# Attention steps of a head pair in another order: the pair block second, the three-chunk step last of its block

## Chip, cores, metric

The kernel runs on all 8 cores of one Trainium2 chip, as one launch in which every core executes the same program on its own data. Cores 0 to 3 each take one latent sample (1024 tokens) and two context requests (512 tokens); cores 4 to 7 take six context requests each. So every core has 1536 tokens. The metric is the device time of the slowest core, in microseconds (us). Engines are named as in the profile: PE (TensorE), DVE (VectorE), ACT (ScalarE), POOL (GpSimd), SP (SyncE).

## What is computed

Four layers; layers 0 and 2 are attention, 1 and 3 convolution, each followed by an MLP. Only the attention matters here. Latent tokens lie on a 16 x 64 grid and attend to a window of 8 rows by 16 columns with a bias, and to 256 cached context keys; context tokens attend densely to the 256 tokens of their request:

```python
def na_context(h, w_qkv, w_o):
    ...
    s = jnp.einsum('bqhd,bkhd->bhqk', q, k).astype(jnp.float32) * (HEAD_DIM ** -0.5)
    p = jax.nn.softmax(s, axis=-1).astype(v.dtype)
...
def na_latent(h, k_ctx, v_ctx, w_qkv, w_o, rpb):
    ...
    bias = jnp.where(mask, rel, -jnp.inf)
    scale = HEAD_DIM ** -0.5
    s_loc = jnp.einsum('brjqhd,brjkhd->bhrjqk', qg, kb).astype(jnp.float32) * scale + bias[None]
    s_ctx = jnp.einsum('brjqhd,blhd->bhrjql', qg, k_ctx).astype(jnp.float32) * scale
    p = jax.nn.softmax(jnp.concatenate([s_loc, s_ctx], axis=-1), axis=-1).astype(v.dtype)
    o = (jnp.einsum('bhrjqk,brjkhd->brjqhd', p[..., :n_loc], vb)
         + jnp.einsum('bhrjql,blhd->brjqhd', p[..., n_loc:], v_ctx))
```

## The kernel before

An attention layer works through 8 head pairs of two heads. The 1536 tokens of a core are 6 query blocks of 256. Blocks 0 to 3 are the first 1024 tokens, blocks 4 and 5 the two requests at the end. `unit_steps` cuts a block into steps: block 0 to 3 has one step over the cached context ("ctx") and then two or three "own" steps over chunks of 128 keys of its own; blocks 4 and 5 have a single "pair" step. That makes 3, 4, 4, 3, 1 and 1 steps, 16 for a head pair and 128 for the layer. Below, c1 is the ctx step of block 1, o1a, o1b, o1c are its own steps in the order of the kernel before (chunks 1 and 2; chunks 3, 4, 5; chunk 0), and p4, p5 are the pair steps. Step o1c, and o2c of block 2, cover one chunk and are 128 queries wide; the other steps are 512 columns wide.

A step k passes three engines. `scores` multiplies keys by queries on PE (line 1150) into two PSUM banks, 0 and 1 for even k and 2 and 3 for odd k. An own step then has a bias and a gate added by DVE, one instruction for each chunk (line 1514), which moves the sum to SBUF; that empties the banks. ACT takes the exponential (`probs`: line 1339 for own steps, from SBUF; 1345 for ctx and 1348 for pair steps, straight out of the banks, which empties them). `values` multiplies by V and by ones on PE (lines 1178, 1181), accumulating over the steps of a block in PSUM bank 4 or 5, which alternate from block to block (`st["bank"]`). After the last step of a block ACT takes Ln and Exp of the sum (`sums`: 1356, 1361) and DVE multiplies and empties the bank (`finish`: 1522).

The order is written by hand in the loop over odd k in `attention`. One turn of it, named here by s = k mod 16 in its head pair, issues scores of k+1 and k+2, then values of k-2 and k-1, then a piece of the stream: projections for the next head pairs (line 1115), which fill PE while the other engines work. On ACT a turn holds the exponential of the first of k+1, k+2, with a step that is not own before one that is; then the sums of blocks that ended in this turn; then the other exponential. On DVE it holds the biases of k+1 and k+2, then `finish`, then the copies that empty the banks of the stream (1433, 1499). The stream has 9 products of 8 matmul pairs in head pairs 0 to 3, 6 in pairs 4 and 5, 4 in pair 6 (ending at turn s = 11) and 8 output products in pair 7. In pair 7 the blocks come in the order 4, 5, 0, 1, 2, 3. The exponential of step n writes a buffer that values of step n-4 must have read.

POOL loads the bias table of head pair hp+2 after the last bias step of pair hp, casts K and V, and loads weights; SP stores K and V.

Of the kernel before, what the change touches and what calls it, by code (L numbers as in the profile page):

```python
# [101 lines left out]
def chunk_rows(c):  # L102
    out = []
    for rq in range(16):
        rs = row_start(rq)
        if rs <= 2 * c + 1 and rs + 7 >= 2 * c:
            out.append(rq)
    return out
# [168 lines left out]
def unit_steps(blk):  # L277

    if blk >= 4:
        return [("pair", [(kc, kc * 256) for kc in range(2)], 512)]  # L280
    out = [("ctx", [(lc, lc * 256) for lc in range(2)], 512)]
    rows = {c: [r for r in chunk_rows(c) if blk * 4 <= r < blk * 4 + 4] for c in range(8)}
    for chunks in (((0, 1), (2, 3)), ((1, 2), (3, 4, 5), (0,)), ((5, 6 - 2), (3, 6, 7), (2,)), ((4, 5), (6, 7)))[blk]:
        o, ent = 0, []
        for c in chunks:
            ent.append((c, rows[c][0], len(rows[c]), o))
            o += 64 * len(rows[c])
        assert o <= 512
        out.append(("own", ent, o))
    assert sorted(e[0] for st in out[1:] for e in st[1]) == [c for c in range(8) if rows[c]]  # L290
    return out


def make_plan():
    p = Plan()
    at = p.at
# [205 lines left out]
    def attention(l, arriving=None, room=None):  # L502
        i = l // 2
# [46 lines left out]
        def oprod(fch, t, lo=0, hi=8, ctx=None):  # L550
            def evac(b):
                residual("o", l, fch // 4, fch % 4, t, fch, 16, b, ctx, 4)
                if ctx is None:
                    stored = [at["kv_store", p.n["stage"] - 1 - m] for m in range(4)]
                    p.add("act", "squares", "sq_early", (l, fch), at["resid", "o", l, 0, fch, t], stored)
                    at["sq", l, 1, fch, t] = at["sq_early", l, fch]
                    if 0 < fch < 7:
                        p.add("pool", "presum_pool", "presum", (l, 1, fch, t), None, None, None)
            return group("oprod", (l, fch, t), pieces["o", fch // 4], at["att_out", i, 7, 4 * t // 2 + 1], lo, hi, evac)
# [38 lines left out]
        def ada_now():  # L598
            if ("ada", 0) in pieces and pieces["adas"]:
                n, la, ja = pieces["adas"].pop(0)  # L600
                b, freed = p.bank(6, 8)
                p.add("pe", "products", "ada", (la, ja), n, b, freed)
                p.drop_piece(n)
                if p.place[n] == 5 and len(pieces["adas"]) > 2:
                    p.load_piece(5, ("products", p.count["products"]))
                p.freed[b] = p.add("dve", "mods", "mods", (la, ja), b)
                if ja in (3, 9):
                    p.add("dve", "mods", "coef", (la, ja // 6))
        pieces["adas"] = [pieces["ada", m] for m in range(6)] if l == 0 else []

        steps = []
        for hp in range(8):
            for blk in (0, 1, 2, 3, 4, 5) if hp < 7 else (4, 5, 0, 1, 2, 3):
                kinds = unit_steps(blk)
                for m, (kind, ent, width) in enumerate(kinds):
                    steps.append({"hp": hp, "blk": blk, "kind": kind, "ent": ent, "width": width,
                                  "first": m == 0, "last": m == len(kinds) - 1})
# [6 lines left out]
        def scores(k):  # L624
            st = steps[k]
            b = 2 * (k % 2)
            p.add("pe", "products", "scores", (i, k), st, b, (p.freed[b], p.freed[b + 1]))
            if st["kind"] == "own":
                st["z"] = p.turn("z")
                for e in range(len(st["ent"])):  # L630
                    p.freed[b] = p.add("dve", "biased", "biased", (i, k, e), st, b, st["z"])

        def probs(k):
            st = steps[k]
            b = 2 * (k % 2)
            if st["kind"] == "own":
                p.add("act", "probs", "probs", (i, k), st, b, st["z"])
                p.n["z_slot", st["z"]] = ("probs", i, k)
            else:
                p.freed[b] = p.add("act", "probs", "probs", (i, k), st, b, None)  # L640
            p.freed[b + 1] = p.freed[b]

        def values(k):
            st = steps[k]
            p.add("pe", "products", "pv", (i, k), st, p.freed[st["bank"]] if st["first"] else None)

        def sums(k):
            st = steps[k]
            key = (i, st["hp"], st["blk"])
            if ("recip_at", st["bank"]) in p.n:  # L650
                p.n[("recip_before",) + key] = p.n["recip_at", st["bank"]]
            p.n["recip_at", st["bank"]] = ("att_out",) + key
            p.add("act", "recip", "sumln", key, k, st)
            p.add("act", "recip", "recip", (i, st["hp"], st["blk"]), st)

        def finish(k):
            st = steps[k]
            p.freed[st["bank"]] = p.add("dve", "att_out", "att_out", (i, st["hp"], st["blk"]), st)

        def stream_of(hp):  # L660
            out = []
            if hp < 6:
                if hp == 0:
                    out += [proj(1, 1, 1, 6, 8), proj(0, 1, 1, 6, 8), proj(0, 1, 2, 6, 8), proj(1, 1, 2, 6, 8)]
                else:
                    out += [proj(1, hp + 1, 1, 6, 8), proj(0, hp + 1, 1, 6, 8), proj(0, hp + 1, 2, 6, 8),
                            proj(1, hp + 1, 2, 6, 8)]
                out += [vprod(1, blk, 6, 8) for blk in range(3 * hp, 3 * hp + 3)] if hp < 4 else []
                out += [proj(0, hp + 2, 0, 6, 8), proj(1, hp + 2, 0, 6, 8)]
            elif hp == 6:  # L670
                out += [proj(0, 7, 2, 6, 8), proj(1, 7, 2, 6, 8), proj(1, 7, 1, 6, 8), proj(0, 7, 1, 6, 8)]
            return out
# [6 lines left out]
        for k in range(1, 128, 2):  # L679
            hp, s = divmod(k, 16)  # L680
            if s == 1:
                assert not stream
                stream = stream_of(hp)
                done, begin, total = 0, 0, 8 * len(stream)
                span = 16 if hp < 6 else 12
                pos = 0
            if (hp, s) in ((1, 3), (1, 11), (3, 3), (4, 3), (5, 3), (6, 3)):
                ada_now()
            if hp == 7 and s == 5:
                stream = [oprod(fch, 2, 6, 8) for fch in range(8)]  # L690
                begin, span, total, done = 4, 12, 64, 0
            if k < 127:
                scores(k + 1)
                scores(k + 2)
            for n in (k - 2, k - 1):
                if n >= 0:
                    values(n)
            ended = [n for n in (k - 2, k - 1) if n >= 0 and steps[n]["last"]]
            ready = sorted((n for n in (k + 1, k + 2) if n < 128), key=lambda n: steps[n]["kind"] == "own")
            for n in ready[:1]:  # L700
                probs(n)
            for n in ended:
                sums(n)
            for n in ready[1:]:
                probs(n)
            for n in ended:
                finish(n)
            if stream:
                want = min(total, -(-total * (s - begin + 1) // span))
                while done < want:  # L710
                    mm = min(want - done, 8 - pos)
                    stream[0](pos, pos + mm)
                    pos += mm
                    done += mm
                    if pos == 8:
                        stream.pop(0)
                        pos = 0
            if s == 15:
                if hp + 2 < 8:
                    p.add("pool", f"ld_tab{hp % 2}", "tab", (i, hp + 2), at["biased", i, k - 2, 1], by=16)  # L720
                if hp == 3:
                    p.drop_piece(pieces["v", 1])
                if hp % 2 == 0:
                    p.drop_piece(pieces["qk", hp // 2])
# [199 lines left out]
    for l in range(DEPTH):  # L924
        if l % 2 == 0:
            attention(l, ctx0 if l == 0 else None, room)
        else:
            conv(l)
        mlp(l, (2, 0, 1) if l % 2 == 0 else (0, 1, 2))
# [961 lines left out]
```

## Time and profile before

| what | us |
|---|---|
| median of 3 runs | 2391.0 (2389.86 to 2394.23) |
| the profiled execution | 2396.57 |
| its span on the slowest core (core 0) | 2395.0 |
| spans of the 8 cores | 2383.9 to 2395.0 |
| attention steps, first layer | about 100 to 332 |
| attention steps, second layer | about 1265 to 1481 |
| PE busy | 2282.3 (95%) |
| DVE busy | 1502.9 (63%) |
| ACT busy | 1310.4 (55%) |

Shares of the whole span hide that stages differ. In the MLPs PE is busy nearly all the time. The attention steps are short and pass from engine to engine, so they are to be read by head pair and by turn: the idle time of PE, what released it, and what stood in the queue of the releaser. The mean granted TensorE clock was 0.985 to 0.990 of full speed on every core.

### The profile page before, as it was taken

What the parts mean: (1) busy time and instruction counts of PE and PEld (TensorE: products, weight loads), DVE (VectorE), ACT (ScalarE), POOL (GpSimd) and SP (SyncE); (2) the same over time, 40 slices, a digit from 0 to 9 for tenths busy, and PEclk for the clock granted to TensorE, in tenths of its full rate; (3) what the DMA queues carried; (4) which work ended last, traced back from release to release, by engine and by line L of the source; (5) the groups of instructions that cost most, each with busy time, mean ns of one, the idle gap of its engine ahead of it and who ended that gap; (6) DMA issues with size and microseconds to landing.
All of it is one profiled execution on the core that took longest, in us unless ns stands there. A gap on an engine that the chain in (4) does not pass through costs nothing.

```text
span 2395.0 us, 43618 instructions; the slowest of 8 cores (2383.9 to 2395.0 us)
## 1 busy us (share of the span) xinstructions
PE 2282.3 (95%) x15708; PEld 1107.5 (46%) x15708; DVE 1502.9 (63%) x2080; ACT 1310.4 (55%) x2086; POOL 318.9 (13%) x451
## 2 busy tenths in 40 slices
PE   3899899999999999999999998999999999999997
PEld 1355544444445534444445554444444454444443
DVE  1567667778456688779356776787855657632335
ACT  3456777657253577558245677764735346620324
POOL 1211131000002041100011112200000113100000
PEclk9899999999999999999999999999999999999999
DMA  9865518666224207686234451466632330322322
GB/s 198 181 137 132 111 24 159 111 116 108 45 44 83 57 11 121 112 150 106 53 84 111 106 106 28 81 111 109 115 62 41 78 67 19 62 46 52 53 53 106
DMA packets 74219, 212.56 MB, mean 89 GB/s; under 512 B 7436, under 2 KB 13708, under 8 KB 73880
## 3 DMA queue, kind: packets, MB, share of 16 engines
q0 software_dynamic: 49168, 169.30, 40.3%
q1 hardware_dynamic: 24840, 40.46, 5.0%
q8 instruction: 130, 2.13, 0.4%
q14 instruction: 81, 0.66, 0.1%
HBM read 332.73 MB, written 31.48 MB: 152 GB/s over the span
## 4 chain that ended last, share of the span: by engine, by line
PE 85%; DVE 5%; issue 3%; ACT 3%; DMA 3%; POOL 1%; SPq 0%; ACTq 0%; DVEq 0%; another core or an unknown queue 0%; POOLq 0%
PE ps L1066 63%; PE ps L1115 11%; PE ps L1199 3%; PE ps L1150 2%; DVE scr L1514 2%; PE ps L1178 2%; DMA ring<-wall 2%; PE ps L1181 2%; PE ps L1089 1%; DVE big L1609 1%; DMA scr<-big 1%; DVE xTs L1484 0%; SPq L1791 0%; ACT scr L1348 0%; ACT scr L1356 0%
## 5 line engine op out<-in xcount | busy, mean ns | idle before, releaser
L1066 PE MATMUL ps<-hTs,ring 128*128 128x512 bf16 x4160 | 908.7, 380 | 7.3 <-ACT hTs L1419 7.3
L1066 PE MATMUL ps<-big,ring 128*128 128x512 bf16 x3072 | 667.0, 379 | 0.0
L1066 PEld LDWEIGHTS ps<-hTs,ring 128*128 128x128 bf16 x4160 | 407.0, 98 | 499.2 <-issue 14.7
L1066 PEld LDWEIGHTS ps<-big,ring 128*128 128x128 bf16 x3072 | 300.5, 98 | 362.3
L1484 DVE SCALAR_TENSOR_TENSOR xTs<-ps,mod,xTs 128x512 f32<-128x512 f32 x288 | 212.9, 748 | 265.3 <-PE ps L1066 250.8
L1490 DVE TENSOR_TENSOR big<-big 128x512 bf16<-128x512 f32 x384 | 263.2, 692 | 171.0 <-ACT big L1329 165.6
L1329 ACT ACTIVATE big<-ps 128x512 f32<-128x512 f32 x384 | 224.4, 590 | 257.8 <-PE ps L1066 216.5
L1284 ACT ACTIVATE scr<-xTs 128x512 bf16<-128x512 f32 x184 | 112.3, 624 | 245.3 <-DVE xTs L1484 216.7
L1514 DVE SCALAR_TENSOR_TENSOR scr<-ps,vecs_s,scr 128x512 f32<-128x512 f32 (+1 forms) x320 | 194.8, 664 | 37.6 <-PE ps L1150 37.0
L1339 ACT ACTIVATE scr<-scr 128x1024 bf16<-128x1024 f32 (+1 forms) x160 | 147.1, 919 | 114.6 <-DVE scr L1514 114.6
L1115 PE MATMUL ps<-hTs,ring 128*64 128x512 bf16 (+1 forms) x1408 | 192.7, 390 | 10.3 <-DMA ring<-wall 5.5
L1274 ACT ACTIVATE ada_first<-ada_first 128x1024 f32<-128x1024 f32 x144 | 152.0, 1056 | 88.7 <-DVE ada_first L1458 70.3
L1274 ACT ACTIVATE big<-big 128x1024 f32<-128x1024 f32 x144 | 152.0, 1056 | 76.5 <-DVE big L1458 73.5
L1458 DVE TENSOR_TENSOR ada_first<-big,scond_r 128x1024 f32<-128x1024 bf16 x144 | 175.4, 1218 | 17.6 <-DMA big<-wada 17.5
L1633 POOL DMA_DIRECT2D ring<-wall x97 | 69.6, 718 | 836.5 <-PE ps L1066 638.6
L1458 DVE TENSOR_TENSOR big<-big,scond_r 128x1024 f32<-128x1024 bf16 x144 | 175.4, 1218 | 0.0
L1475 DVE TENSOR_TENSOR scr<-xTs,ps 128x512 f32<-128x512 f32 x216 | 138.7, 682 | 45.5 <-ACT ps L1305 43.5
L1320 ACT ACTIVATE hTs<-scr,mod,coef 128x512 bf16<-128x512 f32 x192 | 142.0, 804 | 42.0 <-DVE scr L1475 41.9
L1115 PEld LDWEIGHTS ps<-hTs,ring 128*64 128x64 bf16 (+1 forms) x1408 | 88.0, 111 | 80.3 <-issue 24.2
L1178 PE MATMUL ps<-scr,big 128*64 128x256 bf16 (+3 forms) x1024 | 116.9, 272 | 5.7 <-issue 3.2
L1181 PE MATMUL ps<-scr,onesb 128*64 128x256 bf16 (+3 forms) x1024 | 112.1, 266 | 0.0
L1150 PE MATMUL ps<-big 64*128 64x256 bf16 (+3 forms) x1024 | 82.5, 265 | 29.6 <-DVE scr L1514 17.2
(106 smaller groups left out, 1911.3 us busy)
## 6 DMA issues: line engine op xcount, KB each, us to landing
ring<-wall POOLq DMA_DIRECT2D x97, 1024.0 KB, 10.3
big<-wada POOLq DMA_DIRECT2D x72, 512.0 KB, 6.5
kTo<-big SPq DMA_DIRECT2D x48, 256.0 KB, 3.9
vo<-big SPq DMA_DIRECT2D x48, 256.0 KB, 2.5
scr<-tabs POOLq DMA_DIRECT2D x16, 736.0 KB, 8.1
big<-wall POOLq DMA_DIRECT2D x7, 1024.0 KB, 20.8
yT<-scr SPq DMA_DIRECT2D x24, 256.0 KB, 2.1
xTs<-xT POOLq DMA_DIRECT2D x2, 2048.0 KB, 52.5
```

Of the source, the lines that this page charges most:

```text
L1066: ins = e.matmul(ps[b], lhsT=wv[:, kc, fc * fw:(fc + 1) * fw], rhs=src[:, kc, t * 512:(t + 1) * 512], start=(kc == 0), stop=(kc == nk - 1))
L1115: ins = e.matmul(ps[b][side * cols:(side + 1) * cols, :], lhsT=lhs[:, o + side * cols:o + (side + 1) * cols], rhs=rhs, start=(kc == 0), st ...
L1178: e.matmul(ps[b][64 * par:64 * par + 64, c0:c0 + n], lhsT=src[:, c, h * 64:(h + 1) * 64], rhs=pt[:, par, o:o + n], start=first, stop=True, ...
L1181: ins = e.matmul(ps[b][64 * par:64 * par + 64, 256 + c0:256 + c0 + n], lhsT=ones_b[:, 0:64], rhs=pt[:, par, o:o + n], start=False, stop=Tr ...
L1274: e.activation(out=ada_p[r % 2], in_=ada_p[r % 2], func=AF.Copy, accum_out=ada_acc[:, j % 2, 2 * (h % 2) + c, s_:s_ + 1]).then_inc(sems["a ...
L1320: e.activation(out=hT[:, c, t * 512:(t + 1) * 512], in_=ntmp[m % 3][:, :], func=AF.Identity, scale=coefs[l % 2][:, k, c, s_:s_ + 1], bias= ...
L1329: e.activation(out=relu_t[u % 3][:, :], in_=ps[b], func=AF.Relu).then_inc(sems["relu"], 1)
L1339: e.activation(out=pT[k % 4][:, :, 0:n], in_=zb[z % 2][:, :, 0:n], func=AF.Exp).then_inc(sems["probs"], 1)
L1458: e.tensor_tensor(out=ada_p[r % 2], in0=ada_w[h % 2][:, c, :], in1=scond_r[:, s_, :], op=ALU.mult).then_inc(sems["ada_mul"], 1)
L1484: e.scalar_tensor_tensor(out=out, in0=in0, scalar=mods[l % 2][:, g0 + fch, s_:s_ + 1], in1=out, op0=ALU.mult, op1=ALU.add).then_inc(sems[" ...
L1490: e.tensor_tensor(out=hid[:, (j % 4) * 4 + fc, t * 512:(t + 1) * 512], in0=relu_t[u % 3][:, :], in1=relu_t[u % 3][:, :], op=ALU.mult).then ...
L1514: e.scalar_tensor_tensor(out=zb[z % 2][:, :, o:o + n], in0=two[:, :, o:o + n], scalar=V("gate", 1, c * 4 + blk), in1=tab[hp % 2][:, :, o0: ...
```

## The change

Head pairs 0 to 6 take their blocks in the order 0, 4, 1, 2, 3, 5; pair 7 keeps 4, 5, 0, 1, 2, 3. In blocks 1 and 2 the one-chunk step comes second of the own steps and the three-chunk step last. The table load waits for the last bias instruction of the last own step within five, instead of a fixed step. Block 4 now takes bank 5, block 1 bank 4, block 2 bank 5 and block 3 bank 4.

```diff
-    for chunks in (((0, 1), (2, 3)), ((1, 2), (3, 4, 5), (0,)), ((5, 6 - 2), (3, 6, 7), (2,)), ((4, 5), (6, 7)))[blk]:
+    for chunks in (((0, 1), (2, 3)), ((1, 2), (0,), (3, 4, 5)), ((5, 4), (2,), (3, 6, 7)), ((4, 5), (6, 7)))[blk]:
...
-            for blk in (0, 1, 2, 3, 4, 5) if hp < 7 else (4, 5, 0, 1, 2, 3):
+            for blk in (0, 4, 1, 2, 3, 5) if hp < 7 else (4, 5, 0, 1, 2, 3):
...
-                    p.add("pool", f"ld_tab{hp % 2}", "tab", (i, hp + 2), at["biased", i, k - 2, 1], by=16)
+                    n = max(n for n in range(k - 4, k + 1) if steps[n]["kind"] == "own")
+                    last_biased = at["biased", i, n, len(steps[n]["ent"]) - 1]
+                    p.add("pool", f"ld_tab{hp % 2}", "tab", (i, hp + 2), last_biased, by=16)
```

The steps of a head pair, grouped as the turns issue their scores (s = 15 of the pair before, then s = 1 to 13):

```
before   c0 o0a | o0b c1 | o1a o1b | o1c c2  | o2a o2b | o2c c3  | o3a o3b | p4  p5
changed  c0 o0a | o0b p4 | c1  o1a | o1c o1b | c2  o2a | o2c o2b | c3  o3a | o3b p5
```

DVE, head pair 4 of the second attention layer, turns s = 1 to 7. L1514 (L1516 in the changed kernel) is a bias, with its heads x queries; L1522 (L1524) is `finish`; the others empty banks of the stream. Before:

```order
L1514 SCALAR_TENSOR_TENSOR scr<-ps,vecs_s,scr 128x2x256 x2
L1522 TENSOR_TENSOR big<-ps,scr 128x256
L1514 SCALAR_TENSOR_TENSOR scr<-ps,vecs_s,scr 128x2x256 x3
L1514 SCALAR_TENSOR_TENSOR scr<-ps,vecs_s,scr 128x2x192
L1514 SCALAR_TENSOR_TENSOR scr<-ps,vecs_s,scr 128x2x64
L1522 TENSOR_TENSOR big<-ps,scr 128x256
L1499 COPY big<-ps 128x512
L1514 SCALAR_TENSOR_TENSOR scr<-ps,vecs_s,scr 128x2x128
L1433 TENSOR_SCALAR big<-ps 128x512
L1514 SCALAR_TENSOR_TENSOR scr<-ps,vecs_s,scr 128x2x256 x3
L1514 SCALAR_TENSOR_TENSOR scr<-ps,vecs_s,scr 128x2x192
L1514 SCALAR_TENSOR_TENSOR scr<-ps,vecs_s,scr 128x2x64
```

Changed:

```order
L1516 SCALAR_TENSOR_TENSOR scr<-ps,vecs_s,scr 128x2x256 x2
L1524 TENSOR_TENSOR big<-ps,scr 128x256
L1516 SCALAR_TENSOR_TENSOR scr<-ps,vecs_s,scr 128x2x256 x2
L1524 TENSOR_TENSOR big<-ps,scr 128x256
L1501 COPY big<-ps 128x512
L1516 SCALAR_TENSOR_TENSOR scr<-ps,vecs_s,scr 128x2x128
L1516 SCALAR_TENSOR_TENSOR scr<-ps,vecs_s,scr 128x2x256
L1516 SCALAR_TENSOR_TENSOR scr<-ps,vecs_s,scr 128x2x192
L1516 SCALAR_TENSOR_TENSOR scr<-ps,vecs_s,scr 128x2x64
L1524 TENSOR_TENSOR big<-ps,scr 128x256
L1435 TENSOR_SCALAR big<-ps 128x512
L1516 SCALAR_TENSOR_TENSOR scr<-ps,vecs_s,scr 128x2x256 x2
```

Before, five bias instructions in a row stand for two wide own steps, twice; now two wide bias instructions stand alone in the turns s = 3 and 7, and the four in a row at s = 5 begin with the narrow one. `finish` stands once in each of the turns s = 1, 3 and 5.

ACT, the end of the same head pair, turns s = 11 to 15 and the first of the next pair. L1339 (L1341) is the exponential of an own step, L1345 (L1347) of a ctx step, L1348 (L1350) of a pair step, L1356 and L1361 (L1358 and L1363) are `sums`. Before:

```order
L1339 ACTIVATE scr<-scr 128x1024
L1356 ACTIVATE scr<-ps 128x256
L1361 ACTIVATE scr<-scr 128x256
L1339 ACTIVATE scr<-scr 128x1024
L1348 ACTIVATE scr<-ps 128x1024 x2
L1345 ACTIVATE scr<-ps,vecs_s 128x1024
L1356 ACTIVATE scr<-ps 128x256
L1361 ACTIVATE scr<-scr 128x256
L1356 ACTIVATE scr<-ps 128x256
L1361 ACTIVATE scr<-scr 128x256
L1339 ACTIVATE scr<-scr 128x1024
```

Changed:

```order
L1341 ACTIVATE scr<-scr 128x1024
L1350 ACTIVATE scr<-ps 128x1024
L1358 ACTIVATE scr<-ps 128x256
L1363 ACTIVATE scr<-scr 128x256
L1341 ACTIVATE scr<-scr 128x1024
L1347 ACTIVATE scr<-ps,vecs_s 128x1024
L1358 ACTIVATE scr<-ps 128x256
L1363 ACTIVATE scr<-scr 128x256
L1341 ACTIVATE scr<-scr 128x1024
L1350 ACTIVATE scr<-ps 128x1024
```

The two exponentials of pair steps side by side, with two own steps ahead of them and two `sums` behind, are now apart: p5 stands between two own steps, and each turn has one `sums` at most.

## Rows read from the trace of the kernel before

**Rows 1.** The page: the chain of work that ended last, shares of the span
```profile
PE 85%; DVE 5%; issue 3%; ACT 3%; DMA 3%; POOL 1%; SPq 0%; ACTq 0%; DVEq 0%; another core or an unknown queue 0%; POOLq 0%
```

**Rows 2.** Windows of the second attention layer, one head pair each (pairs 1, 5, 6, 7)
```profile
core 0: us, PE busy (x) PEld busy (x) DVE busy (x) ACT busy (x) POOL busy (x), PEclk, DMA share, GB/s
...
1294.70:1322.30 27.60, 27.42 (x340) 16.38 (x336) 20.06 (x35) 18.72 (x29) 5.07 (x8) 1.00 0.52 124
...
1403.00:1427.90 24.90, 22.66 (x292) 13.55 (x290) 18.17 (x32) 18.76 (x29) 3.22 (x5) 1.00 0.50 106
1427.90:1452.70 24.80, 20.12 (x266) 12.01 (x262) 16.11 (x30) 18.71 (x29) 2.56 (x4) 1.00 0.27 64
1452.70:1481.30 28.60, 24.89 (x292) 15.15 (x293) 19.48 (x35) 21.62 (x35) 5.36 (x5) 0.94 0.21 39
```

**Rows 3.** Waits of TensorE in the second attention layer: who, for whom, us, times, longest
```profile
PE ps L1150 <- DVE scr L1514: 7.5, 16, 1.2
PE ps L1150 <- ACT scr L1348: 4.5, 5, 2.1
PE ps L1178 <- ACT scr L1339: 1.5, 4, 0.8
```

**Rows 4.** Waits of TensorE, first attention layer (its L1348 row reads as in rows 3)
```profile
PE ps L1150 <- DVE scr L1514: 8.5, 14, 1.2
```

**Rows 5.** Timeline of TensorE in head pair 4, second layer: start, us, instructions, [idle before <- releaser]
```profile
1381.60 0.63 PE L1150 MATMUL ps<-big 64*128 64x256 bf16 x10
...
1382.97 0.30 PE L1178 MATMUL ps<-scr,big 128*64 128x256 bf16 x2 [0.19 <-ACT scr L1339]
...
1385.32 0.40 PE L1150 MATMUL ps<-big 64*128 64x256 bf16 x4 [0.26 <-DVE scr L1514]
...
1391.50 0.40 PE L1150 MATMUL ps<-big 64*128 64x256 bf16 x4 [0.82 <-DVE scr L1514]
...
1397.57 0.39 PE L1150 MATMUL ps<-big 64*128 64x256 bf16 x4 [0.54 <-DVE scr L1514]
...
1400.95 0.40 PE L1150 MATMUL ps<-big 64*128 64x256 bf16 x4 [0.38 <-ACT scr L1348]
```

**Rows 6.** Window of head pair 4, scores to scores
```profile
1378.72:1403.57 24.85, 22.67 (x292) 13.58 (x290) 18.56 (x33) 18.24 (x28) 3.28 (x5) 1.00 0.50 106
```

**Rows 7.** Timeline of VectorE in the same head pair
```profile
1380.05 1.40 DVE L1514 SCALAR_TENSOR_TENSOR scr<-ps,vecs_s,scr 128x512 f32<-128x512 f32 x2
...
1382.33 2.84 DVE L1514 SCALAR_TENSOR_TENSOR scr<-ps,vecs_s,scr 128x512 f32<-128x512 f32 x5
...
1386.70 0.47 DVE L1514 SCALAR_TENSOR_TENSOR scr<-ps,vecs_s,scr 128x256 f32<-128x256 f32 x1
```

**Rows 8.** Timeline of ScalarE in the same head pair
```profile
1393.70 0.40 ACT L1339 ACTIVATE scr<-scr 128x256 bf16<-128x256 f32 x1
1396.20 1.06 ACT L1339 ACTIVATE scr<-scr 128x1024 bf16<-128x1024 f32 x1 [2.10 <-DVE scr L1514]
1397.16 0.36 ACT L1356 ACTIVATE scr<-ps 128x256 f32<-128x256 f32 x1
1397.62 0.42 ACT L1361 ACTIVATE scr<-scr 128x256 f32<-128x256 f32 x1
1397.94 1.04 ACT L1339 ACTIVATE scr<-scr 128x1024 bf16<-128x1024 f32 x1
1398.89 1.92 ACT L1348 ACTIVATE scr<-ps 128x1024 bf16<-128x1024 f32 x2
```

**Rows 9.** Windows around the head pair change 6 to 7, second and first layer (granted clock)
```profile
1456.00:1458.00 2.00, 2.00 (x20) 1.01 (x18) 1.17 (x3) 1.82 (x5) 0.00 (x0) 0.50 1.00 199
304.00:306.00 2.00, 1.44 (x22) 0.65 (x16) 1.59 (x4) 1.82 (x5) 0.00 (x0) 1.00 1.02 201
```

**Rows 10.** The page: DMA issues
```profile
scr<-tabs POOLq DMA_DIRECT2D x16, 736.0 KB, 8.1
```

## Prediction

> **What bounds the kernel.** I read the chain of waits first. PE holds 85% of it [rows 1], so a gain can only come from time in which PE stands still. In an MLP there is little of that. I then cut the attention steps into head pairs by the windows view, subtracting PE's busy time from the width. In the second attention layer PE stands still for 0.2 us in head pair 1, 2.2 in pair 5, 4.7 in pair 6 and 3.7 in pair 7 [rows 2]. The reason is the stream: it is long in pairs 0 to 3 and covers the other engines, and short from pair 4 on. The table of PE's waits says who ends them: the scores wait for the bias work of DVE (7.5 us in 16 waits) and for ACT's exponentials of pair steps (4.5 us in 5 waits), and values wait for an exponential of an own step (1.5 us in 4) [rows 3]. In the first attention layer the bias wait is 8.5 us [rows 4] and the one for pair steps again 4.5 us in 5 [rows 3]. ACT is busy 18.7 us in each of these pairs and DVE 16.1 to 20.1 [rows 2], so neither is full over a pair of 24.9 us; the waits come from work that is bunched.
>
> The timeline of head pair 4 shows the bunches. PE idles five times, 0.19 + 0.26 + 0.82 + 0.54 + 0.38 = 2.19 us [rows 5], which is all of 24.85 - 22.67 = 2.18 us between busy and span [rows 6]. The second to fourth of these are the second scores of a turn that come after two wide own steps: DVE needs 2.84 us for their five biases, against 1.40 for one wide step and 0.47 for a narrow one [rows 7]. The fifth is ACT's: two own exponentials (1.06, 1.04), a pair of sums between them (0.36 + 0.42) and then two pair-step exponentials, 1.92 us for both, of which the second empties the banks that PE waits for [rows 8]. The first is values of o0b, waiting for its exponential behind the sums of p5. I also count about 0.1 us for each wait beyond the idle time, since the matmuls after it start on an empty pipeline: four take 0.40 us after a wait, and ten without one 0.63, or 0.25 for four [rows 5]. With 5 x 0.1 = 0.5 us, PE without any wait would need 24.85 - 2.18 - 0.5 = 22.2 us for head pair 4.
>
> **The change, part by part.** No instruction is added or dropped except the waits; every step keeps its matmuls, biases and exponentials. What changes is who shares a turn.
>
> Biases. The turns before ask DVE for 1.40, 2.84, 0.47, 2.84, 0.47, 2.84, 0 and 1.40 us [rows 7]. Changed, they ask for 1.40 in six turns and 0.47 + 1.40 = 1.9 in two. A turn without waits takes PE 22.2 / 8 = 2.8 us in pair 4. The scores of o1a and o1b start at 1381.60 [rows 5], their biases run from 1382.33 for 2.84 us [rows 7], and the next turn's second scores start at 1385.32 [rows 5], 3.7 us after, where PE would have been there after 2.8 + 0.3. With 1.9 us of biases the same path takes 2.8 and fits. So the three bias waits of pair 4, 0.26 + 0.82 + 0.54 us [rows 5], should go with their refill: 1.6 + 0.3 = 1.9 us.
>
> Pair steps. The queue of 1.06 + 0.78 + 1.04 + 1.92 us on ACT [rows 8] is split, and the double sums become single ones in two turns. The wait of 0.38 [rows 5] goes: 0.5 us with refill. What is late next is ACT itself. A turn with two wide exponentials and sums costs it 1.05 + 1.0 + 0.8 = 2.85 us, a turn without sums 2.1 and one with a narrow step 0.40 + 0.8 + 1.05 = 2.25. Four turns of the changed order (s = 1, 3, 13, 15) are of the first kind, two of the third and two of the second: 20.1 at this rough price, 18.7 by its busy time [rows 2]. At s = 13 and 15 and at s = 1 and 3 these are neighbours. In them ACT falls a little behind PE's 2.8, above all as p4 and p5 are now the second step of a turn: their exponential writes a buffer that values of the step four before, issued in the same turn, must have read, so it starts about 1.2 us into the turn. Then 1.2 + 0.95 + 0.8 + 1.05 = 4.0 us pass until o0b or o3b has its exponential, and values want it 2.8 + 1.0 = 3.8 us after the turn's start. So the first wait, 0.19 [rows 5], stays, and a second like it, 0.2 to 0.4, arises at o3b. Both ends: no wait left in the pair (22.2 us, or 21.8 if refill costs 0.2 each), or three times 0.8 us of ACT waits left (24.2). I take 22.5, near the sum above, since it has ACT with 3.8 us to spare in the pair. Pairs 4 and 5 gain 2.4 us each.
>
> Head pair 6. Its stream ends at s = 11, so the last two turns hold only scores and values, 1.5 us of PE, and ACT's 18.7 us set the floor together with PE's 20.1 [rows 2]. Of the 4.7 us idle there I expect the bias waits to go (half of it, 2.3) and of the rest, ACT's queue of pair steps, that part which the moved pair step took, 1.0: 3.3 us. Bounds: 2.3, and all 4.7.
>
> Head pair 7 keeps its block order; only the narrow steps move. Its output products are long and cover DVE, and its waits hang on ACT's sums behind the first own exponential of a turn, which stay. 0.2 us, between -0.5 and 1.
>
> Head pairs 0 to 3. The stream makes a turn about 3.5 us, and 0.2 us of idle is left [rows 2]; refill of two or three short waits brings it to 0.5 us. Bounds 0 and 0.9. ACT's 2.85 is covered; were the cover gone, these pairs would behave as pair 4.
>
> Edits that cost nothing: the table load waits one turn longer, some 3 us, for a load that lands in 8.1 us [rows 10] and is wanted a whole head pair (25 us) later. Behind it in POOL's queue are the next turn's casts of K and V, which wait for later work of DVE anyway. SP's stores follow the same copies in the same order. Banks 4 and 5 are in a rival below.
>
> Sum of a layer: 4 x 0.5 + 2 x 2.4 + 3.3 + 0.2 = 10.3 us. The first attention layer has the same waits [rows 4], so 20.6 us in all, and nothing downstream takes a fixed time: the MLP that follows is PE's own work. The profiled execution took 2396.57 us with a span of 2395.0, 5.6 us over the median of 2391.0; the sum gives 2376 for it and 2391.0 - 20.6 = 2370.4 for the median.
>
> **A rule beside a row.** The granted clock fell to half, 1.2 GHz, at 1456 to 1458 us, as PE had gone through the thin end of head pair 6, while the same place of the first layer (304 us) shows the full 2.4 GHz [rows 9]. The Trainium skill, "TensorE: Matmul & The Clock Gate", section "Part 1: The HAM clock gate", says that the throttled state is the default and that activity releases it. By that rule a denser head pair 6 could spare this dip, one layer's loss of at most 1 us, and the sum would be 2369.4; by the row of the first layer the thin end need not trip it, and the sum stays.
>
> **Rivals.** (1) ACT becomes the bound of pairs 4 to 6. It stands in one queue, and 4.0 us from scores to exponential against 3.8 is a narrow miss; if every sums turn adds 0.3 us more, six such turns in each of three pairs and two layers give back 6 x 3 x 2 x 0.3 = 11 us: 2381. Against: ACT's 18.7 busy of 24.9.
> (2) Slower: the hand-over of bank 4. Blocks now alternate banks with a one-step block between, so values of c1 must wait for `finish` of block 0, one turn before; in the old order that bank had been free since p5. The same holds for c0 of the next pair after block 3, twice in a pair. The point from which it decides: `finish` must come within 3.8 us of the scores of its turn; I reckon 3.1 for it (ctx exponential, sums, finish behind ACT's backlog). If ACT is later than that by more than 0.7 us, PE stands with the scores and stream behind the values queued. At the mean of ACT's waits now, 4.5 / 5 = 0.9 us [rows 3], plus refill, 28 such waits cost 28, and 20.6 gained leaves +7.4: 2398. At the longest, 2.1 us, it is +41.
> (3) The gain is hidden or given back: the layer ends earlier, but weights for the MLP or the first layer's loads set its pace, and only the second layer gains: 2391 - 10.3 = 2381. PE has no such wait in these tables, which speaks against it.
> (4) The bias waits were a cover for ACT alone, and removing them moves the same idle time to ACT's exponentials: no change, 2391.
> (5) More than forecast: all idle time of pairs 4 to 6 goes: 4 x 0.7 + 2 x 2.9 + 5 + 0.5 = 14.1 a layer, 2363.
>
> **From cases to numbers.** Forecast 0.60, (1) 0.15, (2) 0.05, (3) 0.06, (4) 0.07, (5) 0.07. About 0.2% (4.8 us) is what a measurement of this kernel can tell from no change. Faster by more: forecast, (1), (3), (5) = 0.88; within: 0.07; slower: 0.05. The range runs from (5) with a little room, 2362, to (1) and (3), 2383; outside lie (2), (4) and some of the edges.
>
> **What would show it.** In the changed profile the scores' wait for L1514's work should fall from 7.5 to under 2 us in the second layer and the wait for pair exponentials from 4.5 to under 2; head pair 5 should take 22.5 us, pair 1 27.1, pair 6 about 21.5; busy times of DVE and ACT should stay. The waits of values for own exponentials (1.5 us) should stay or rise to 4. I am wrong if values wait for `finish` (line 1522's work), if pair 5 stays above 24, or if the pairs shrink and the span does not.

## The result, and the profile after

| | before | changed |
|---|---|---|
| median, runs of one comparison, us | 2393.84 | 2370.61 |
| ratio | | 0.9902, interval 0.989 to 0.9913 |
| profiled execution, span of the slowest core, us | 2395.0 | 2368.6 |
| median of the cores' spans, die 0 and die 1, us | 2389.2, 2389.9 | 2365.1, 2364.1 |

The change makes the kernel 1.0% faster, 23 us by the medians and by the ratio. (Some executions of these kernels have one die at a lower granted clock and take longer, 2420 us and more; the ratio leaves them out.) The page's chain of waits shows it: DVE held 5% of it [rows 1] and holds 2%. This is its line in the changed kernel:

```profile
PE 87%; ACT 3%; issue 3%; DMA 3%; DVE 2%; POOL 1%; SPq 0%; another core or an unknown queue 0%; ACTq 0%; DVEq 0%; POOLq 0%
```

The windows of the second attention layer, for head pairs 1, 5, 6 and 7 of the changed kernel (slowest core, 3; columns as in [rows 2]). Pairs 1 and 5 are cut from the scores of turn s = 1 to those of the next pair; the cut between pairs 6 and 7 is not, and lies 1.8 us inside pair 7:

```profile
1283.10:1309.98 26.88, 26.88 (x338) 16.21 (x336) 20.52 (x36) 19.56 (x29) 5.06 (x8) 1.00 0.55 128
...
1386.22:1408.70 22.48, 22.14 (x290) 13.64 (x289) 18.05 (x33) 19.14 (x29) 3.21 (x5) 1.00 0.56 117
1408.70:1431.90 23.20, 19.67 (x264) 11.73 (x264) 16.43 (x30) 20.01 (x30) 3.27 (x5) 1.00 0.29 69
1431.90:1456.80 24.90, 23.30 (x270) 13.96 (x272) 17.53 (x30) 18.31 (x29) 4.64 (x4) 0.93 0.24 44
```

Pair 1 has no idle time left (26.88 busy in 26.88). Pair 5 takes 22.48 us, with 0.34 idle where it had 2.24 [rows 2]. Pair 6 still has 3.5 us and pair 7 1.6 us by these windows; cut at the scores (1408.70 to 1430.06) pair 6 takes 21.36 us with 2.1 us idle. The tables of PE's waits for the two attention layers, the second first (who <- for whom: us, times, longest):

```profile
PE ps L1180 <- ACT scr L1341: 2.6, 7, 0.9
PE ps L1152 <- ACT scr L1350: 1.7, 2, 1.4
PE ps L1152 <- DVE scr L1516: 1.2, 3, 0.6
```

```profile
PE ps L1152 <- DVE scr L1516: 4.4, 5, 2.2
PE ps L1180 <- ACT scr L1341: 1.8, 4, 0.8
...
PE ps L1180 <- DVE big L1524: 0.2, 1, 0.2
```

Against [rows 3] the wait of the scores for bias work fell from 7.5 to 1.2 us in the second layer, and against [rows 4] from 8.5 to 4.4 in the first, where 2.2 us of the 4.4 are one wait in the first turn of the layer; the wait for pair steps fell from 4.5 to 1.7. Values wait a little more for exponentials of own steps, 2.6 us in 7 against 1.5 in 4. The wait of values for `finish` (L1524) is one of 0.2 us in the first layer.

For a finer comparison I took the start of each turn's first scores from PE's timeline. A head pair then lasts from its turn s = 1 to that of the next, and 6+7 runs from s = 1 of pair 6 to the last scores of the layer. In us, second layer, slowest core of each profile:

| pair | before | changed | less |
|---|---|---|---|
| 0 | 29.19 | 28.59 | 0.60 |
| 1 | 27.60 | 26.88 | 0.72 |
| 2 | 27.80 | 26.89 | 0.91 |
| 3 | 27.60 | 26.89 | 0.71 |
| 4 | 24.85 | 22.46 | 2.39 |
| 5 | 24.84 | 22.48 | 2.36 |
| 6+7 | 47.65 | 44.67 | 2.98 |
| sum | 209.53 | 198.86 | 10.67 |

Taken apart, pair 6 goes from 23.47 to 21.36 us, 2.1 less, and pair 7 from 24.18 to 23.31, 0.9 less. The 0.60 of pair 0 is within the spread of the cores. The granted clock falls to half near the start of this layer on six of the 8 cores before and on seven changed: changed, pair 0 takes 28.30 to 28.65 us with this dip and 26.96 without; before, 28.88 to 29.34 and 27.65. Pairs 1 to 5 agree within 0.02 us on all cores.

In the first layer the time from first to last scores fell from a median of 219.4 us over the 8 cores to 209.5, 9.9 us, with more spread from core to core. The two layers account for some 21 us of the 23. In the profiled executions the stretch behind the second layer's last scores also takes 2.7 us less (medians over the cores 918.8 and 916.1), the one before the first scores 2.1 less, and the one between the layers 1.8 more; with one such execution of each kernel I can't say that the change did it.

How a turn runs now: s = 5 of head pair 4, in which o1c and o1b get their scores at 1369.78 and block 4 ends. DVE first (four biases, `finish`, a stream bank, the next bias), then ACT (exponential of o1c, the sums, exponential of o1b):

```profile
1370.64 1.92 DVE L1516 SCALAR_TENSOR_TENSOR scr<-ps,vecs_s,scr 128x256 f32<-128x256 f32 x4
1372.52 0.42 DVE L1524 TENSOR_TENSOR big<-ps,scr 128x256 bf16<-128x256 f32 x1
1372.86 0.68 DVE L1435 TENSOR_SCALAR big<-ps 128x512 bf16<-128x512 f32 x1
1373.45 1.40 DVE L1516 SCALAR_TENSOR_TENSOR scr<-ps,vecs_s,scr 128x512 f32<-128x512 f32 x2
```

```profile
1371.21 0.42 ACT L1341 ACTIVATE scr<-scr 128x256 bf16<-128x256 f32 x1 [0.66 <-DVE scr L1516]
1371.54 0.37 ACT L1358 ACTIVATE scr<-ps 128x256 f32<-128x256 f32 x1
1371.99 0.42 ACT L1363 ACTIVATE scr<-scr 128x256 f32<-128x256 f32 x1
1372.66 1.06 ACT L1341 ACTIVATE scr<-scr 128x1024 bf16<-128x1024 f32 x1 [0.24 <-DVE scr L1516]
```

The narrow o1c has its bias first, so its exponential is over early, the sums are done by 1372.4, and `finish` starts right as the biases end, with no idle time. The turn takes PE 2.67 us. What is left to PE in this head pair is two waits of 0.17 us. The first is values of o0b, in turn s = 3, for an exponential that stands behind the sums of p5 in ACT's queue; the second is the same for o3b behind the sums of block 2, in s = 15. The first:

```profile
1367.93 0.30 PE L1180 MATMUL ps<-scr,big 128*64 128x256 bf16 x2 [0.17 <-ACT scr L1341]
```

### The profile page after: what moved, and what is told of

The parts are those of the page before. It is cut to its first block, busy times and chain, and to the rows that moved or that the text cites. A ratio compares the mean times of both kernels' runs of the same rounds, so it can differ in the third digit from the quotient of the medians.

```text
span 2368.6 us, 43618 instructions; the slowest of 8 cores (2357.6 to 2368.6 us)
## 1 busy us (share of the span) xinstructions
PE 2275.0 (96%) x15708; PEld 1105.5 (47%) x15708; DVE 1506.0 (64%) x2080; ACT 1321.5 (56%) x2086; POOL 318.3 (13%) x451
## 4 chain that ended last, share of the span: by engine, by line
PE 87%; ACT 3%; issue 3%; DMA 3%; DVE 2%; POOL 1%; SPq 0%; another core or an unknown queue 0%; ACTq 0%; DVEq 0%; POOLq 0%
PE ps L1068 63%; PE ps L1117 13%; PE ps L1201 3%; PE ps L1152 2%; PE ps L1180 2%; DMA ring<-wall 2%; PE ps L1183 2%; PE ps L1091 1%; DVE big L1611 1%; DMA scr<-big 1%; ACT scr L1341 1%; DVE scr L1516 1%; ACT hTs L1322 0%; SPq L1793 0%; DVE xTs L1486 0%
## 5 line engine op out<-in xcount | busy, mean ns | idle before, releaser
L1516 DVE SCALAR_TENSOR_TENSOR scr<-ps,vecs_s,scr 128x512 f32<-128x512 f32 (+2 forms) x320 | 196.5, 665 | 32.6 <-PE ps L1152 30.6
L1341 ACT ACTIVATE scr<-scr 128x1024 bf16<-128x1024 f32 (+1 forms) x160 | 147.7, 924 | 49.7 <-DVE scr L1516 48.7
L1646 POOL DMA_DIRECT2D big<-wada x72 | 38.9, 541 | 525.7 <-DVE big L1460 494.7
```

What stands on the lines that cost most here:

```text
L1341: e.activation(out=pT[k % 4][:, :, 0:n], in_=zb[z % 2][:, :, 0:n], func=AF.Exp).then_inc(sems["probs"], 1)
L1516: e.scalar_tensor_tensor(out=zb[z % 2][:, :, o:o + n], in0=two[:, :, o:o + n], scalar=V("gate", 1, c * 4 + blk), in1=tab[hp % 2][:, :, o0: ...
```

## Experiments

"Turn" times below are from the timelines as above. "Pair 4" is the time of head pair 4 of the second layer, "layer" the time from turn s = 1 of pair 0 to the last scores. Ratios are to the kernel before, with intervals of 95%.

| kernel | blocks | chunks | sums | ratio (interval) | pair 4 | layer |
|---|---|---|---|---|---|---|
| before | old | old | after the first exponential | 1 | 24.85 | 209.5 |
| changed | new | new | after | 0.9902 (0.989 to 0.9913) | 22.46 | 198.9 |
| e1 | new | old | after | 0.9977 (0.9966 to 0.9989) | 24.38 | 204.2 |
| e2 | old | new | after | 1.0025 (1.0013 to 1.0036) | 25.71 | 212.9 |
| e3 | old | old, half biases | after | 0.9915 (0.99 to 0.9931) | 23.07 | 200.1 |
| e4 | new | new, half biases | after | 0.9887 (0.9869 to 0.9905) | 22.42 | 196.8 |
| e5 | new | old | before | 0.9907 (0.989 to 0.9923) | 22.74 | 199.3 |
| e6 | 0, 1, 4, 2, 3, 5 | new | after | 0.9965 (0.9953 to 0.9978) | 23.90 | 205.3 |
| e7 | old | old | before | 0.9978 (0.9969 to 0.9988) | 24.43 | 205.2 |
| e8 | new | new | before | 0.9899 (0.9884 to 0.9913) | 22.46 | 198.0 |
| e9 | old | new | before | 0.9936 (0.9916 to 0.9956) | 23.54 | 202.1 |
| e10 | 0, 1, 4, 2, 3, 5 | new | before | 0.9926 (0.991 to 0.9943) | 22.92 | 200.1 |

The column "layer" holds the clock dip of pair 0 too: the slowest cores of e1 and e7 did not have it, and the cores of these runs that did took 205.9 us and 206.3 to 206.9.

### Each part alone

e1 takes only the block order:

```diff
-                for chunks in (((0, 1), (2, 3)), ((1, 2), (0,), (3, 4, 5)), ((5, 4), (2,), (3, 6, 7)), ((4, 5), (6, 7)))[blk]:
+                for chunks in (((0, 1), (2, 3)), ((1, 2), (3, 4, 5), (0,)), ((5, 4), (3, 6, 7), (2,)), ((4, 5), (6, 7)))[blk]:
```

> Block order 0, 4, 1, 2, 3, 5 with the old order of chunks in blocks 1 and 2. Theory (bunched work: a turn is late when DVE has two wide own steps in it, or ACT two pair steps behind two own ones): this order alone leaves no turn with two wide own steps, since o1b shares its turn with the narrow o1c, and splits the pair steps. DVE has 1.9 us of biases there in either chunk order. So it should bring nearly the whole gain: 19 to 23 us under the kernel before, head pair 4 of the second layer at 22.5 to 23 us. Rival (the narrow step first is what lets ACT start its sums early): with the wide o1b first, its exponential comes 1 us later and the sums of p4 after it, so pair 4 takes 23.5 us or more and the gain is 10 to 14 us.

Measured: 0.9977, about 5.5 us less than before, and pair 4 takes 24.38 us. Both expectations of the time miss; the rival's is nearer, and its pair 4 of 23.5 us or more holds. Its timeline shows why. The same turn s = 5 (scores at 1381.52), ACT first (exponential of the wide o1b, then the sums), then DVE, then the wait of PE that follows:

```profile
1384.00 1.06 ACT L1341 ACTIVATE scr<-scr 128x1024 bf16<-128x1024 f32 x1 [1.71 <-DVE scr L1516]
1384.96 0.37 ACT L1358 ACTIVATE scr<-ps 128x256 f32<-128x256 f32 x1
1385.42 0.42 ACT L1363 ACTIVATE scr<-scr 128x256 f32<-128x256 f32 x1
```

```profile
1382.38 1.92 DVE L1516 SCALAR_TENSOR_TENSOR scr<-ps,vecs_s,scr 128x512 f32<-128x512 f32 x4
1385.94 0.42 DVE L1524 TENSOR_TENSOR big<-ps,scr 128x256 bf16<-128x256 f32 x1 [1.64 <-ACT scr L1363]
1386.28 0.68 DVE L1435 TENSOR_SCALAR big<-ps 128x512 bf16<-128x512 f32 x1
1386.88 1.40 DVE L1516 SCALAR_TENSOR_TENSOR scr<-ps,vecs_s,scr 128x512 f32<-128x512 f32 x2
```

```profile
1388.42 0.23 PE L1152 MATMUL ps<-big 64*128 64x128 bf16 x2 [0.74 <-DVE scr L1516]
```

DVE's four biases take the same 1.92 us as in the changed kernel. But ACT takes the wide o1b first, which must wait for its bias, and the sums stand behind it in ACT's queue. `finish` on DVE waits for the sums: 1.64 us of idle time, and everything behind `finish` on DVE waits too, the stream bank and the biases of the next turn, which start at 1386.88, 5.36 us after the scores of s = 5. In the changed kernel that is 1373.45 - 1369.78 = 3.67 us. PE pays 0.74 us in s = 9, before the scores of o2c, and the turns s = 7 to 11 take 3.10, 3.26 and 3.15 us. Part of their length is that they hold other matmuls than in the changed kernel (2.55, 2.68 and 2.51); e5 below has the same steps in the same turns as e1, and takes 2.88, 2.46 and 3.02.

e2 takes only the chunk order:

```diff
-            for blk in (0, 4, 1, 2, 3, 5) if hp < 7 else (4, 5, 0, 1, 2, 3):
+            for blk in (0, 1, 2, 3, 4, 5) if hp < 7 else (4, 5, 0, 1, 2, 3):
```

> The new order of chunks with the old block order 0, 1, 2, 3, 4, 5. Theory: the turns of scores become o1a o1c, o1b c2, o2a o2c, o2b c3, o3a o3b, p4 p5; DVE's turns with two wide own steps fall from three to one, ACT's queue at the end of the head pair stays. In head pair 4 the waits of 0.26 and 0.82 us go, 0.54 and 0.38 stay: 1.3 us a pair in pairs 4 and 5, 1.8 in pair 6, 0.4 each in pairs 0 to 3, so 12 us for both layers, about half of the change. Rival (only the pair step between matters): gain under 4 us.

Measured: 1.0025, 6 us slower than the kernel before, where I expected 12 us faster and the rival a small gain. PE's waits in its second layer, and DVE in its turn s = 3 (the biases of o1a and o1c, then `finish`):

```profile
PE ps L1180 <- ACT scr L1341: 5.6, 14, 0.5
PE ps L1152 <- DVE scr L1516: 5.4, 10, 1.0
PE ps L1152 <- ACT scr L1350: 4.5, 5, 2.1
```

```profile
1386.59 1.79 DVE L1516 SCALAR_TENSOR_TENSOR scr<-ps,vecs_s,scr 128x512 f32<-128x512 f32 x3
1390.03 0.42 DVE L1524 TENSOR_TENSOR big<-ps,scr 128x256 bf16<-128x256 f32 x1 [1.64 <-ACT scr L1363]
```

The bias wait did fall, 7.5 [rows 3] to 5.4 us, but values now wait for exponentials 14 times, and 5.6 us. DVE has only 1.8 us of biases where it had 2.84 [rows 7], and then stands 1.64 us in `finish`, where the kernel before stands 0.59:

```profile
1385.76 0.42 DVE L1522 TENSOR_TENSOR big<-ps,scr 128x256 bf16<-128x256 f32 x1 [0.59 <-ACT scr L1361]
```

2.84 + 0.59 and 1.79 + 1.64 are both 3.43 us. So shorter bias work bought nothing here: `finish` comes when the sums come. And the wide o1b and its 1.5 us of biases, which had run in the shadow of that same wait, now fall in a turn of their own.

### The cost of the biases by itself

e3 is the kernel before, e4 the changed one, each with one line more in the bias job, so that each bias instruction covers half of its query rows, rounded up. The other rows get no bias and are not moved to SBUF either, and the exponential reads there what the buffer held; no instruction is dropped:

```diff
+                rows = (rows + 1) // 2
                 n = rows * 64
```

> The kernel before with each bias instruction on half its query rows (so the other half of an own step's scores is not biased): the five biases of two wide own steps then take about 1.9 instead of 2.84 us on DVE, all else as before. Theory: DVE's waits are most of what the change took away, so this gains 12 to 17 us over the kernel before; the scores' wait for bias work in the second layer falls from 7.5 to under 3 us, while the wait for the exponentials of the pair steps stays near 4 us. Rival (ACT's queue was the cause and DVE only its messenger): gain under 5 us.

Measured: 0.9915, 20 us less than before, more than the 12 to 17 expected. PE's waits in its second layer (L1515 is the bias, L1514 before):

```profile
PE ps L1150 <- ACT scr L1348: 4.4, 5, 1.6
...
PE ps L1150 <- DVE scr L1515: 0.4, 2, 0.2
```

DVE is gone from the table (0.4 of 7.5 us) and ACT's queue of pair steps is untouched, 4.4 us. So without any change of order, shorter bias work brings about nine tenths of what the change brought; in pair 4 it brings 1.8 of 2.4 us. A shorter bias also lets the exponential behind it, and with it the sums, start earlier, so e3 alone does not part the two; e7 below does.

> The changed kernel with each bias instruction on half its query rows (the other half is not biased). Theory: after the change DVE's biases (1.4 or 1.9 us a turn) are under the path of PE, and what is left is ACT's, so this gains at most 3 us over the changed kernel: 20 to 26 us under the kernel before. Rival (DVE still bounds the attention turns, the change only evened it out): 8 us or more over the changed kernel.

Measured: 0.9887, about 3.5 us under the changed kernel, just over the 3 expected, with intervals that overlap. Pair 4 takes 22.42 against 22.46 us; what is gained lies in pairs 6 and 7 (43.1 against 44.7 us, of which 0.4 is a clock dip at the end of pair 6 that the slowest core of e4 did not have). DVE no longer bounds pairs 1 to 5.

### The place of the sums in ACT's queue

After e1 and e2 the theory became: what counts is whether a turn that ends a block has its sums behind the exponential of a wide own step. If it has, `finish` is late and holds up DVE's queue. The edit that tests it:

```diff
-            for n in ready[:1]:
-                probs(n)
-            for n in ended:
-                sums(n)
+            ahead = steps[ready[0]]["kind"] == "own" if ready else False
+            for n in ended if ahead else ():
+                sums(n)
+            for n in ready[:1]:
+                probs(n)
+            for n in () if ahead else ended:
+                sums(n)
```

e5 adds it to e1:

> The block order alone (chunks as before), and in each turn whose first exponential is that of an own step, ACT takes the sums of the ended block ahead of that exponential. New theory (queue order): in the run with the block order alone DVE stood 1.64 us in finish, twice a head pair, as the sums stood behind the exponential of the wide o1b, which waits for its own bias; everything behind finish on DVE, the next biases among it, came late. With the sums ahead, finish is ready when the biases end, and head pair 4 takes 22.5 to 22.8 us as in the changed kernel: 20 to 25 us under the kernel before. Rival (the order of the chunks matters by itself, by what PE has in each turn): stays near the run of the block order alone, 5 us under the kernel before.

Measured: 0.9907, 22 us less than before and by the intervals the same as the changed kernel's 0.9902, where e1 had 0.9977. DVE at the turn that stood 1.64 us in e1 (biases of o1b and o1c, `finish` (L1527 here), stream bank, next biases):

```profile
1373.14 1.92 DVE L1519 SCALAR_TENSOR_TENSOR scr<-ps,vecs_s,scr 128x512 f32<-128x512 f32 x4
1374.98 0.41 DVE L1527 TENSOR_TENSOR big<-ps,scr 128x256 bf16<-128x256 f32 x1
1375.31 0.68 DVE L1438 TENSOR_SCALAR big<-ps 128x512 bf16<-128x512 f32 x1
1375.92 1.41 DVE L1519 SCALAR_TENSOR_TENSOR scr<-ps,vecs_s,scr 128x512 f32<-128x512 f32 x2
```

The idle time in `finish` is gone. The order of the chunks, then, has little worth of its own here: with the sums ahead the old order does as well by the time of the kernel. What the trace shows for it is 0.3 us in each of pairs 4 and 5 (22.74 us against 22.46 in pair 4). In the changed kernel the narrow step first is one way to let the sums pass.

e7 adds it to the kernel before:

> The kernel before with the sums ahead of the first exponential wherever that is of an own step (turns s = 3, 7, 11). DVE's 0.6 us in finish goes in three turns a head pair, but its 2.84 us of biases stay, and they start when they did; ACT's queue at the end of the pair is 0.8 us shorter. Queue order theory: a part only, 3 to 8 us under the kernel before. Rival (the queue order is the whole effect, the two wide steps cost nothing): 15 us or more.

Measured: 0.9978, 5 us, inside the range of the theory. The wait for biases stays (8.0 us in 17, against 7.5 in 16), as the two wide steps are still together. `finish` of turn s = 3 in pair 4 (L1525 here) and PE's wait right after it, then the longest wait of the pair:

```profile
1378.50 0.41 DVE L1525 TENSOR_TENSOR big<-ps,scr 128x256 bf16<-128x256 f32 x1
```

```profile
1378.73 0.40 PE L1153 MATMUL ps<-big 64*128 64x256 bf16 x4 [0.25 <-DVE scr L1517]
...
1384.91 0.40 PE L1153 MATMUL ps<-big 64*128 64x256 bf16 x4 [0.82 <-DVE scr L1517]
```

The 0.59 us of idle time in `finish` is gone, and PE's waits are the 0.26 and 0.82 us of [rows 5] all the same; its turns s = 1 to 13 of pair 4 take as long as before. The biases that PE waits for stand ahead of `finish` in DVE's queue. All that pair 4 gains, 0.4 us, comes at s = 15 (3.38 to 2.97 us): with the sums ahead, ACT has less to do before the two pair-step exponentials, whose wait falls from 4.5 [rows 3] to 3.3 us in the layer. So in pair 4 of the kernel before late sums cost nothing by way of `finish`. There the biases are the cause, and late sums become one where the biases are short, as in e1 and e2.

e6 puts block 4 one place later, e10 adds the sums edit to that:

```diff
-            for blk in (0, 4, 1, 2, 3, 5) if hp < 7 else (4, 5, 0, 1, 2, 3):
+            for blk in (0, 1, 4, 2, 3, 5) if hp < 7 else (4, 5, 0, 1, 2, 3):
```

> The changed kernel with the blocks in the order 0, 1, 4, 2, 3, 5: the turns of scores are o0b c1, o1a o1c, o1b p4, c2 o2a, o2c o2b, c3 o3a, o3b p5. No turn has two wide own steps, and no two pair steps are together. The theory of the prediction (only bunched work counts): as the changed kernel, 21 to 25 us under the kernel before. New theory (queue order): the turn o1a o1c ends block 0, so its sums stand behind the exponential of the wide o1a, and c1 is again the second step of its turn; DVE stands 1.6 us in finish once a head pair. So 8 to 15 us under the kernel before, head pair 4 at 23.3 us or more.

Measured: 0.9965, 8 us, at the low end of the new theory and far from the old one, although this order has no two wide own steps and no two pair steps together. Pair 4 takes 23.90 us. PE's waits in its second layer:

```profile
PE ps L1180 <- ACT scr L1341: 5.1, 14, 0.8
PE ps L1152 <- DVE scr L1516: 5.1, 9, 1.0
```

> The block order 0, 1, 4, 2, 3, 5 with the new chunk order and the sums ahead of the first exponential wherever that is of an own step. Queue order theory: the one turn that was bad there (o1a o1c, with the sums of block 0) is mended, so it comes to the changed kernel within 3 us: 20 to 25 us under the kernel before, where it was 8 without. Rival (the place of p4 in the second turn is what counts): 12 us or less.

Measured: 0.9926, 18 us: the edit more than doubles the gain, but 2 us short of what I expected. By the trace it is 1.3 us behind the changed kernel in the second layer, in pairs 4 and 5; c1 as the second step of its turn is a candidate, and it was not tried alone.

e9 adds the edit to e2:

> The chunk order alone (blocks 0, 1, 2, 3, 4, 5) with the sums ahead of the first exponential wherever that is of an own step. The run with the chunk order alone was 6 us slower than the kernel before, where the prediction's terms gave 12 us less. Queue order theory: all three turns that end a block there (o1a o1c, o2a o2c, o3a o3b) put the sums behind a wide own exponential, with 1.9 us of biases in place of 2.8 to fill DVE's wait for them. With the sums ahead the shorter biases count: 8 to 14 us under the kernel before. Rival (the three-chunk step in one turn with a ctx step is what costs): within 3 us of the kernel before or slower.

Measured: 0.9936, 15 us less than before, just over the 8 to 14 expected, where e2 was 6 more: 21 us from the place of two ACT instructions in each turn that ends a block. The turn of e2 shown above, now (biases of o1a and o1c, then `finish`):

```profile
1372.15 1.79 DVE L1519 SCALAR_TENSOR_TENSOR scr<-ps,vecs_s,scr 128x512 f32<-128x512 f32 x3
1374.57 0.42 DVE L1527 TENSOR_TENSOR big<-ps,scr 128x256 bf16<-128x256 f32 x1 [0.63 <-ACT scr L1366]
```

`finish` waits 0.63 us instead of 1.64, and PE's next turn, s = 5, takes 2.84 instead of 3.54 us.

e8 adds it to the changed kernel, as the version that might beat both:

> The changed kernel with the sums ahead of the first exponential wherever that is of an own step: turns s = 5 and 9 in head pairs 0 to 6, where that step is the narrow o1c or o2c, and s = 5, 9, 13 in pair 7, where DVE stood 1.65 us in finish behind the wide o1a and o2a. Queue order theory: nothing in pairs 0 to 6, and in pair 7 the output products' residuals on DVE come earlier, so that PE's wait for them (0.4 us) and some of the bias waits go: 0 to 4 us under the changed kernel. Rival (ACT is full there, so its order does not matter): equal to the changed kernel.

Measured: 0.9899 against 0.9902, the same by the intervals. The trace has 0.8 us less in the second layer, nearly all of it in pairs 6 and 7. That is too little to tell by time.

## Why the prediction was right, and where it was not

The time: forecast 2370.4 us, measured 2370.61. That is closer than the working deserves, since the kernel before measured 2393.84 beside it and not 2391.0: the gain was 23 us where the sum gave 20.6.

**What bounds the kernel** held: the waits named in [rows 3] are the ones that shrank, and pairs 4 to 7 gave most.

**Biases.** The three bias waits of pair 4 went, as said, and the turn s = 5 takes 2.67 us. e3 and e7 together show that the bunched biases are the main cause in the kernel before. But the step that carried it failed as an argument. It compared 2.8 us of path with 3.1 of PE and called that a fit, with the biases alone on the path. With short biases `finish` is on it as well, between these biases and the next ones, and it hangs on ACT's sums. By the same working the old order of chunks would have fitted too, since its four biases take the same 1.92 us; e1 shows that it does not. I treated the swap of the chunks as a detail of the bias sum, and it was worth 18 us of the 23 once the block order was in. The prediction came out since in the changed order, in pairs 0 to 6, each turn that ends a block begins on ACT with a ctx or pair step or a narrow one. The prediction had not asked for that, so here it was luck. I had worked out ACT's order of a turn only for s = 1 and 13.

**Pair steps.** ACT's queue split as said: 4.5 to 1.7 us of waits. The wait for o0b stayed, 0.17 us against 0.19 [rows 5], and a second one came at o3b: the turns s = 3 and 15 take 3.19 us, where s = 3 of pair 4 in the first layer, which has no wait, takes 2.83. So such a wait costs 0.36 us, 0.19 beyond the idle time, and not 0.1. Pair 4 at 22.46 and pair 5 at 22.48 us meet the 22.5, but not by its terms: without any wait the pair would take some 21.7 us (22.46 - 2 x 0.36), where the prediction has 22.2, and its own waits on top of that, 0.19 and 0.2 to 0.4 with 0.1 each, would have made 22.8 to 23.0, and it took 22.5.

**Pairs 0 to 3** gained 0.73 us each (0.60, 0.72, 0.91, 0.71) against 0.5, **pairs 6 and 7** 2.98 together against 3.5. The sum of a layer, 10.67 against 10.3, hides these two misses of size, which offset each other in part (+0.9 and -0.5). Pair 6 by itself gained 2.1 us, under the prediction's lower bound of 2.3: its window in [rows 2] is 1.3 us longer than the pair, and of its 4.7 us of idle time 4.25 are left when it is cut at the scores. Pair 7 gained 0.9 against 0.2, inside its bounds.

**Rivals.** (1) ACT as the bound did not come about in pairs 4 and 5. Pair 6 is nearer to it: ACT is busy 18.3 of its 21.36 us, and of PE's 2.1 us idle there 1.2 are waits for ACT and 0.9 for DVE. (2) The hand-over of bank 4 did not show: no wait of values for `finish` in the second layer. (3) Both layers gained, and the span followed. (4) and (5) did not occur; e4 comes near (5) only by taking work away.

**The rule beside the row.** The granted clock of the changed kernel, second layer, at the same thin end of head pair 6:

```profile
1430.00:1432.00 2.00, 0.52 (x7) 0.29 (x8) 0.42 (x1) 1.91 (x4) 0.72 (x1) 1.00 0.00 0
...
1434.00:1436.00 2.00, 1.93 (x18) 1.32 (x20) 1.64 (x4) 1.73 (x4) 0.00 (x0) 0.50 1.02 205
...
1438.00:1440.00 2.00, 1.23 (x16) 1.03 (x18) 1.92 (x4) 1.01 (x2) 0.00 (x0) 1.00 0.14 27
```

It fell to half again, 1.2 GHz, as at [rows 9], with PE idle for 1.5 of the 2 us from 1430; the first layer of this core kept 2.4 GHz again. One core is not the rule here: at this place the clock fell on all 8 cores before and on six changed in the second layer, and on six and five in the first. In the changed kernel's second layer the two cores without the dip take 44.27 us for pairs 6 and 7, the six with it 44.55 to 44.80. So on the slowest core the spared dip that I had weighed from the Trainium skill, "TensorE: Matmul & The Clock Gate", section "Part 1: The HAM clock gate", did not come. By that rule activity releases the throttle, and the trace agrees in so far as the clock was full again from 1438, after PE had been busy at half clock.

## What to carry over

When steps pass through engines with queues in order, find for each turn the instruction that waits for another engine in the middle of a queue (here `finish` on DVE, behind the sums on ACT), and follow what stands behind it; a count of the work of each engine in the turn does not show it. Do not add up the parts of an order change: here one part alone was worth 5 us, the other -6, and both together 23. Where two causes mask each other, a run with the cost taken away (e3) and a run with the queue order alone changed (e7) tell them apart; read the second by turn, as its 5 us came from another place than the one that the theory named.

## What was not expected

Shortening the work in a turn made the kernel slower (e2): DVE's biases of 2.84 us had been covering the wait in `finish`, 0.6 us of it visible; with 1.8 us of biases 1.64 us became visible, and the bias work moved to the next turn had to be paid there. Two short ACT instructions of 0.36 and 0.42 us, moved ahead of one of 1.06 us, were worth 21 us of the kernel in that order, 5 in the kernel before and nothing measurable in the changed one.
